# Block sums and block copies in another order behind a differential attention

**Trace summary.** How to read it: one execution, slowest core, us unless ns; L and a number is a source line. 1 busy time by engine, 2 the same in 40 slices (tenths; PEclk the granted TensorE clock), 3 DMA queues, 4 the chain that set the end, 5 groups by cost and what they waited for, 6 DMA issues and landing times.

```text
span 1841.5 us, 32241 instructions
## 1 busy us (share of the span) xinstructions
PE 1736.7 (94%) x13352; PEld 821.4 (45%) x13352; DVE 686.6 (37%) x1635; ACT 390.8 (21%) x950; POOL 198.4 (11%) x233
## 2 busy tenths in 40 slices
PE   5999999999999999999999979999999979998999
PEld 3565546546333333333333323333333348866864
DVE  4368585513323232232231313223232125677330
ACT  2127521502111111111111111111111021352221
POOL 2020000000011011001111010100111021322200
PEclk9999999997999999999999999999999999999999
DMA  9912255114999999999999999999999982210101
GB/s 323 306 55 93 93 129 191 50 69 164 333 398 392 400 404 400 408 390 400 397 404 400 400 394 399 401 399 382 406 399 404 375 300 68 92 47 6 41 1 46
DMA packets 127389, 495.27 MB, mean 269 GB/s; under 512 B 22715, under 2 KB 64613, under 8 KB 78088
## 3 DMA queue, kind: packets, MB, share of 16 engines
q1 hardware_dynamic: 110608, 466.91, 65.3%
q0 software_dynamic: 11264, 19.27, 4.4%
q10 hardware_dynamic: 5368, 7.00, 1.1%
HBM read 481.08 MB, written 17.43 MB: 271 GB/s over the span
## 4 chain that ended last, share of the span: by engine, by line
PE 69%; DMA 22%; DVE 5%; issue 1%; SPq 1%; ACT 1%; POOL 0%; ACTq 0%; POOLq 0%; DVEq 0%
PE bank L1968 22%; DMA ring<-in_exp_w_dram 20%; PE bank L1991 10%; PE bank L605 7%; PE bank L442 6%; PE bank L1165 6%; PE bank L455 4%; PE bank L813 1%; PE bank L824 1%; PE bank L804 1%; SPq L1302 1%; DMA arena<-in_x_dram 1%; PE bank L1956 1%; DVE arena L1088 1%; PE bank L2185 1%
## 5 line engine op out<-in xcount | busy, mean ns | idle before, releaser
L1968 PE MATMUL bank<-ring,arena 128*32 128x512 f32 x5568 | 638.6, 599 | 29.0 <-DMA ring<-in_exp_w_dram 19.9
L1968 PEld LDWEIGHTS bank<-ring,arena 128*32 128x32 f32 x5568 | 170.9, 110 | 381.3 <-issue 328.0
L1991 PE MATMUL bank<-ring,arena 128*32 128x512 f32 (+1 forms) x3392 | 308.6, 517 | 17.3 <-DMA ring<-in_exp_w_dram 16.1
L1991 PEld LDWEIGHTS bank<-ring,arena 128*32 128x32 f32 x3392 | 109.4, 110 | 220.1 <-issue 173.9
L1618 ACT ACTIVATE arena<-bank,mod,small 128x96 f32<-128x96 f32 (+2 forms) x256 | 87.7, 424 | 547.3 <-PE bank L1956 547.3
L2486 DVE COPY arena<-bank 128x8 f32<-128x8 f32 (+1 forms) x32 | 5.3, 165 | 365.0 <-PE bank L1941 355.0
L2500 DVE TENSOR_TENSOR arena<-bank,arena 128x512 f32<-128x512 f32 x87 | 54.9, 684 | 193.4 <-PE bank L1968 193.4
L1469 POOL DMA_INDIRECT expert_sums<-arena,dst_r x50 | 78.2, 1564 | 435.8 <-issue 389.5
L442 PE MATMUL bank<-hT,ring 128*128 128x512 f32 x256 | 117.3, 610 | 1.7 <-ACT hT L1148 1.1
L1460 POOL DMA_INDIRECT arena<-h_rows,src_i x32 | 32.6, 1018 | 576.7 <-PE bank L1956 469.6
L1165 PE MATMUL bank<-hT,ring 128*128 128x512 f32 x192 | 85.5, 594 | 0.0
(11 more groups left out here) (449 smaller groups left out, 1853.1 us busy)
## 6 DMA issues: line engine op xcount, KB each, us to landing
ring<-in_exp_w_dram SPq DMA_DIRECT2D x384, 1024.0 KB, 27.5
ring<-in_ada_w_dram SPq DMA_DIRECT2D x24, 1024.0 KB, 12.7
ring<-in_w_in_dram SPq DMA_DIRECT2D x23, 1024.0 KB, 8.0
ring<-in_w_out_dram SPq DMA_DIRECT2D x4, 1024.0 KB, 6.3
arena<-in_x_dram ACTq DMA_DIRECT2D x1, 2048.0 KB, 17.5
ring<-in_w_in_dram SPq DMA_DIRECT2D x8, 256.0 KB, 5.2
ring<-in_w_out_dram SPq DMA_DIRECT2D x8, 256.0 KB, 5.5
ring<-in_w_out_dram SPq DMA_DIRECT2D x4, 512.0 KB, 8.2
```

Of the source, the lines that this page charges most:

```text
L1968: mm = pe.matmul(bank[g][QUAD * c:QUAD * (c + 1), :].rearrange("p (h n) -> p h n", h=2), rowsT[:, k, QUAD * g:QUAD * (g + 1)], w[:, :, SW ...
L1991: mm = pe.matmul(bank[b][QUAD * c:QUAD * (c + 1), 0:width], rowsT[:, g, 2 * q + j, :], w[:, col:col + width], start=(q == 0 and j == 0), s ...
```

**Starting point.**

| | before |
|---|---|
| time, median of three | 1837.14 us |
| profiled execution, its time and its span | 1843.22 us, 1841.5 us |
| TensorE busy | 1736.7 us (94%) |
| VectorE busy | 686.6 us (37%) |
| ScalarE busy | 390.8 us (21%) |
| GpSimd busy | 198.4 us (11%) |
| granted TensorE clock, mean | 0.982 |

**Reference program.**

```python
def _rms(x, w=None):
    xf = x.astype(jnp.float32)
    y = xf * lax.rsqrt(jnp.mean(xf * xf, axis=-1, keepdims=True) + EPS)
    ...
h = jnp.einsum('bsd,de->bse', xn, w_in[l])
qa, ka, va, ga, qr, kr, vr, gr = jnp.split(h, offsets, axis=-1)
...
oa = _diff_attention(qa, ka, va, lam, slopes)
oa = (_rms(oa, subln_w[l]) * (1.0 - lambda_init)).reshape(b, s, DA_WIDTH)
...
orr = _bidirectional_retention(qr, kr, vr, ret_decay_fwd[l], ret_decay_bwd[l]).reshape(b, s, RET_WIDTH)
mixed = jnp.concatenate([oa * jax.nn.silu(ga), orr * jax.nn.silu(gr)], axis=-1)
x = x + jnp.einsum('bse,ed->bsd', mixed, w_out[l])
```

**Change tried.** VectorE sums block C22 of QK_RET ahead of the third token tile, not the fourth; C12 ahead of the fourth tile, not behind the first exponent; C21 ahead of the first exponent, not behind the second. ScalarE copies M5 ahead of the second inverse root, not behind it. TensorE waits for C11 and C12 of the group before only where the two groups share the bank; QK_RET lies in banks 3, 4, 5, and its neighbours in 0, 1, 2.

```diff
             def second():
-                if G >= 1:
+                if G >= 1 and H_BANKS[G][1] == H_BANKS[G - 1][1]:
                     pe.wait_ge(g_z, summed(G - 1, "C11"))
                 multiply("M2", w0[:, 4:8, :], B21, h1, True)
...
             multiply("M6", S2, T2, h0, False)
-            if G >= 1:
+            if G >= 1 and H_BANKS[G][2] == H_BANKS[G - 1][2]:
                 pe.wait_ge(g_z, summed(G - 1, "C12"))
             multiply("M5", S1, T1, h2, True)
...
             inverse_roots(0)
             act_keep(act, QK_RET, "M1+M6")
+            act_keep(act, QK_RET, "M5")
             inverse_roots(1)
-            act_keep(act, QK_RET, "M5")
             inverse_roots(2)
             inverse_roots(3)
...
             for i in range(NT):
+                if i == 2:
+                    dve_sum(dve, QK_RET, "C22")
                 if i == 3:
-                    dve_sum(dve, QK_RET, "C22")
+                    dve_sum(dve, QK_RET, "C12")
...
             dve.wait_ge(dist_ok, 4)
+            dve_sum(dve, QK_RET, "C21")
             exponent(0)
-            dve_sum(dve, QK_RET, "C12")
             exponent(1)
-            dve_sum(dve, QK_RET, "C21")
             exponent(2)
             exponent(3)
```

**Forecast.** After the attention VectorE was taken to set the pace, and the ScalarE copy ahead of the value projection's third product the end. A 2.2 us later copy plus 1.6 us of low clock, over 1837.1 us, gave 1840.9 us, range 1838.4 to 1842.6.

**After the run.** The edit hardly moved the run time (+0.22%).

| | before | after |
|---|---|---|
| time, median of 11 runs each | 1839.2 us | 1842.8 us |
| ratio, 95% interval | | 1.0022, 1.0012 to 1.0031 |
| profiled execution, its time and its span | 1843.22 us, 1841.5 us | 1846.1 us, 1844.3 us |
| TensorE, VectorE, ScalarE, GpSimd busy | 1736.7, 686.6, 390.8, 198.4 us | 1737.7, 688.1, 390.0, 197.8 us |
| granted clock, mean | 0.982 | 0.981 |

What follows compares the result with a forecast made beforehand.

Steps and rivals of the forecast that it cites:

- ScalarE's copy of M1 for the value group: Ahead of the value projection's third product: this copy, ending at 1709.39, sets the end; it starts 2.2 us later.
- M4, the last product of the query and key group: Query and key projection: with C22 brought forward to about 1692.5, M4 starts some 3.5 us sooner, only moving TensorE's idle time.
- the second inverse root move back by 2.2 us: ScalarE after the attention: the copy for M5 now stands before the root, which moves to about 1683.66; VectorE idles.
- VectorE's waits for GpSimd: VectorE's products after the attention: GpSimd holds them up as before, the waits total the same, nothing is won back.
- the low clock, hidden before: At the value projection's third product: a loss of 1.6 us, earlier hidden in the second wait, now on the path.
- TensorE idle some 9 us ahead of the restart: Before the value projection's M6: TensorE, done by about 1703, idles some 9 us until M6 at 1712.3.
- The sum, 2.2 + 1.6 = 3.8 us: Whole kernel: 2.2 us for the later deciding copy plus 1.6 us for the low clock, 3.8 us slower.
- The time, 1840.9 us: Whole kernel: 1840.9 us, range 1838.4 to 1842.6; chances: faster 0.05, within 0.2% 0.43, slower 0.52.
- The base of the sum: Whole kernel: 1837.1 us, the time to which the forecast added its 3.8 us.

**Why the prediction was right or wrong.**

The main cause: two added delays, both on the path. ScalarE's copy of M5, put ahead of the second inverse root, delays the root by 2.08 us and with it VectorE's row of work up to the exponents. And TensorE's two pauses behind the attention, 6.14 and 1.97 us before, became 2.55 and 7.41 us, so that the clock was low at the one restart (M6 of the value group, the third product of that group) from which TensorE runs on almost without a pause to the end. From the first product behind the attention to the end, the span grew from 165.68 to 170.43 us: 2.03 us up to that restart and 2.72 us behind it. With the copy alone put back, the restart came 2.60 us sooner. With multiplications that nobody reads in TensorE's pause, the stretch behind the restart got 2.75 us shorter. With both, 165.13 us remained, and a ratio of 0.9995 (0.9986 to 1.0003).

Point by point:

- The prediction took ScalarE's copy of M1 for the value group to set the end, not the sum C22: right. M4, the last product of the query and key group, started 3.6 us sooner (3.5 forecast), and TensorE then waited 7.41 us for that copy instead of 1.97.
- It had the second inverse root move back by 2.2 us, and VectorE's waits for GpSimd come to the same total: right in the sum. The root came 2.08 us later. With the copy moved alone the restart was 2.63 us later, because the four VectorE products that fell into GpSimd's operations then took 9.54 us together instead of 8.99. The early sum C22 filled such a wait and took about 0.6 us off again (8.93 us for the four in the changed kernel). So the same total is two opposite effects that cancel. Net 2.03 us, forecast 2.2.
- It had the low clock, hidden before, fall on the path and cost 1.6 us: the mechanism was right, and this is the term that was mis-sized. It measured 2.78 us (9.92 us against 7.14 for the first two products from the restart). The forecast took the size from the restart behind a 6.14 us pause, as if the loss belonged to the kernel. It does not: the two products lost 1.5 us behind a pause of 9.29 us.
- It had TensorE idle some 9 us ahead of the restart: the pause was 7.41 us. The forecast let M4 run at full clock once its own pause was short. M4 took 5.38 us, not the 3.6 us of full clock, so TensorE was done later. The restart did not move with that, as VectorE and ScalarE set it.
- The sum, 2.2 + 1.6 = 3.8 us: the trace has 4.75 us, the timed runs 4.0 us (2.2 to 5.7). The direction held. That the ratio came out as forecast (1.0021, measured 1.0022) is partly luck, as the interval holds both 3.8 and 4.75 us.
- The time, 1840.9 us and at most 1842.6: it was 1842.8 us, outside the range. The base of the sum failed here. It was the median of three runs, 1837.14 us; over 11 runs the unchanged kernel's median was 1839.2 us, and over two later sets of 23 runs 1839.66 and 1839.23 us. Its first three runs lay within 1.6 us of each other, its eleven within 10.5 us. The range allowed for errors in the two terms and nothing for the base. From 1839.2 us the same 3.8 us give 1843.0 us.
- The other parts did nothing that can be seen. The waits that TensorE dropped had never held it up: before, M1 and M2 of the value group ran through without a break, and so did M6 and M5; C11 and C12 had long been summed, C12 at 1703.1 us for an M5 that starts behind 1713 us.

The whole gain of the change, M4's earlier start, went into a longer wait one step further on. The number of operations that VectorE does ahead of the deciding copy was the same before and after.

**What to carry to other kernels.**

Before a sum or a copy is moved to free an engine sooner, look for that engine's last wait in the stretch: if the last wait is for something else, an earlier start only moves pause time to that last wait, and this can cost more than before, when the clock is then low at the restart that counts (9.92 us for two products that took 7.14). In an engine that works in order, a step that waits for its input (here 2.86 us for a bank) belongs behind the short step on which another engine waits. And where an engine must wait for a busy neighbour anyway, an operation that the neighbour does not block can cost nothing in that place (the early sum C22, with the copy put back, even left the restart 0.57 us sooner than before).

**What the runs showed of the hardware.**

- The loss from the low clock does not follow from the length of the pause ahead of it. The first two products behind the restart (M6 and M5 of the value group) lost 2.78 us behind a pause of 7.41 us, but 1.5 us behind one of 9.29 us. In the first case the granted clock was back at 1.00 some 5.6 us after the restart, in the second 3.4 us after it. Behind the same pause of 2.55 to 2.57 us, the 16 matmul records of M4, the last product of the query and key group, took 5.38 and 5.22 us in two kernels and 3.69 us in a third, though up to there the three do the same. The Trainium skill ("TensorE: Matmul & The Clock Gate", Part 1: The HAM clock gate) has such a spread for a kernel's start: one and the same kernel measured 6, 11 or 14 slow matmuls. The rows here show the like behind a pause.
- The clock can fall after TensorE is at work again: behind the pause of 2.55 us it was 1.00 in the pause, 0.97 over the next 1.50 us and 0.57 over the 3.90 us after that, with TensorE busy throughout both.
- TensorE kept its full clock over 7.07 us of multiplications that nobody reads and a pause of 2.17 us behind them, and over 8.80 us of them and a pause of 0.63 us: the granted clock was 1.00 up to the restart and over the 7.00 us behind it in both.
- A multiplication of 128x128 by 128x256 in f32 shows as two matmul records, 0.216 us from start to start at full clock (30 multiplications: 60 records in 13.11 us).
- A VectorE operation that takes one input from a bank ran in 0.69 us in the middle of a GpSimd operation on SBUF, while those with both inputs in SBUF took up to 2.73 us.
